# Chunked attention of the first block: both heads of a pair in one step, in two halves of TensorE's array

**Profiler page.** The page is one execution under the profiler, slowest core; times in us unless marked ns, Lnnn a source line. Parts: engine busy times, 40 slices in busy tenths (PEclk is TensorE's granted clock), DMA queues, the critical chain, the costliest instruction groups (busy, mean ns, idle before and its releaser), DMA issues.

```text
span 2766.1 us, 34610 instructions
## 1 busy us (share of the span) xinstructions
PE 2733.6 (99%) x12666; PEld 2208.7 (80%) x12666; DVE 1554.4 (56%) x3210; ACT 1034.5 (37%) x1341; POOL 393.5 (14%) x114
## 2 busy tenths in 40 slices
PE   8999999999999999999999999999999999999998
PEld 6666888888876678888888888888888888888886
DVE  4456411113987886569998666666534444444444
ACT  4545322214345654332223444544422222222223
POOL 0000455542000002433444000000000000000000
PEclk9999999999999999999999999999999999999999
DMA  4111222222211112223343354444556555555553
GB/s 178 46 46 46 92 92 106 95 93 102 94 61 62 47 61 97 102 107 122 143 153 137 122 214 181 168 166 175 215 211 206 188 191 201 184 195 199 182 198 105
DMA packets 120591, 372.14 MB, mean 135 GB/s; under 512 B 6976, under 2 KB 72640, under 8 KB 91584
## 3 DMA queue, kind: packets, MB, share of 16 engines
q1 hardware_dynamic: 117968, 333.74, 34.2%
q10 hardware_dynamic: 2016, 35.33, 3.3%
q0 software_dynamic: 528, 2.10, 0.2%
HBM read 301.93 MB, written 69.21 MB: 134 GB/s over the span
## 4 chain that ended last, share of the span: by engine, by line
PE 85%; DVE 12%; issue 2%; ACT 1%; DMA 0%; DVEq 0%; POOL 0%; POOLq 0%; SPq 0%; ACTq 0%
PE ps L1010 25%; PE ps L1012 25%; PE ps L1011 25%; PE ps L1513 4%; DVE cand_t L2114 1%; DVE cand_t L2110 1%; DVE z L1863 1%; PE ps L1295 1%; PE ps L1183 1%; PE ps L1207 1%; DVE sel L2116 1%; DVE topi L2076 1%; DVE topi L2086 1%; DVE sc L2079 1%; DVE sel L2119 1%
## 5 line engine op out<-in xcount | busy, mean ns | idle before, releaser
L1010 PE MATMUL ps<-hh,wh 128*128 128x512 f32 x1968 | 786.8, 400 | 8.8 <-DVE wl L1606 8.8
L1011 PE MATMUL ps<-hl,wh 128*128 128x512 f32 x1968 | 768.5, 391 | 0.0
L1012 PE MATMUL ps<-hh,wl 128*128 128x512 f32 x1968 | 768.4, 390 | 0.0
L519 ACT ACTIVATE wh<-raw 128x2048 fp32r<-128x2048 f32 x217 | 415.2, 1914 | 763.0 <-PE ps L1012 761.7
L2143 DVE TENSOR_TENSOR wl<-raw,wh 128x2048 fp32r<-128x2048 f32 x101 | 231.7, 2294 | 435.8 <-ACT wh L519 435.8
L1010 PEld LDWEIGHTS ps<-hh,wh 128*128 128x128 f32 x1968 | 370.6, 188 | 105.7 <-issue 23.3
L1012 PEld LDWEIGHTS ps<-hh,wl 128*128 128x128 f32 x1968 | 370.6, 188 | 79.0
L1011 PEld LDWEIGHTS ps<-hl,wh 128*128 128x128 f32 x1968 | 371.1, 189 | 75.1 <-issue 2.6
L1010 PE MATMUL ps<-gah,wh 128*128 128x512 f32 x1024 | 398.3, 389 | 0.0
L1011 PE MATMUL ps<-gal,wh 128*128 128x512 f32 x1024 | 398.3, 389 | 0.0
L1012 PE MATMUL ps<-gah,wl 128*128 128x512 f32 x1024 | 398.3, 389 | 0.0
(11 more groups left out here) (247 smaller groups left out, 3038.7 us busy)
## 6 DMA issues: line engine op xcount, KB each, us to landing
raw<-in_w_slots SPq DMA_DIRECT2D x217, 1024.0 KB, 4.8
a_spill<-ast SPq DMA_DIRECT2D x64, 512.0 KB, 2.6
gate_table<-stage ACTq DMA_DIRECT2D x8, 4096.0 KB, 13.0
at<-a_spill SPq DMA_DIRECT2D x64, 512.0 KB, 5.9
tt<-gate_table SPq DMA_DIRECT2D x64, 512.0 KB, 6.9
xT<-in_x SPq DMA_DIRECT2D x4, 512.0 KB, 7.6
bt<-in_rel_tiles POOLq DMA_DIRECT2D x1, 2048.0 KB, 11.0
out<-pf SPq DMA_DIRECT2D x5, 256.0 KB, 2.9
```

The costliest lines, as they stand in the source:

```text
L519: act.activation(wh[:, b, :], raw[:, b, :], ACT.Copy).then_inc(sem("w_hi"), 1)
L1010: nc.tensor.matmul(bank, whi, xhi, start=start, stop=False)
L1011: nc.tensor.matmul(bank, whi, xlo, start=False, stop=False)
L1012: return nc.tensor.matmul(bank, wlo, xhi, start=False, stop=stop)
```

**Timings so far.**

| what | value |
|---|---|
| time, median of 3 runs | 2766.84 us (2765.68 to 2767.86) |
| the profiled execution | 2767.93 us, span 2766.1 us |
| TensorE matmul busy | 2733.6 us (99%) |
| TensorE weight loads busy | 2208.7 us (80%) |
| VectorE, ScalarE, GpSimd busy | 1554.4 us (56%), 1034.5 us (37%), 393.5 us (14%) |
| granted TensorE clock, mean | 0.997 |
| scores of the chunked stage (L1183), first and last start | 124.3 and 250.6 us |
| values of the chunked stage (L1207), last start | 261.0 us |
| ScalarE's copy of the transposed weights (L691) waited for TensorE, 120 to 285 us | 52.8 us, 27 times |
| VectorE's bias addition (L1704) waited for TensorE, 120 to 285 us | 26.2 us, 15 times |
| TensorE's values waited for that copy, 120 to 285 us | 0.9 us, once |

**Reference program.**

```python
def chunked_relpos_attention(q, k, v, rel_bias):
    qc = (q * d ** -0.5).reshape(b, h, nc, CHUNK, d)
    ...
    scores = jnp.einsum('bhcqd,bhckd->bhcqk', qc, kb)
    p = jnp.arange(CHUNK)[:, None]
    m = jnp.arange(BAND)[None, :]
    rel = jnp.clip(N_PREV_CHUNKS * CHUNK + p - m, -REL_CLIP, REL_CLIP) + REL_CLIP
    bias = rel_bias[:, rel]
    scores = jnp.where(valid, scores + bias[None, :, None], -jnp.inf)
    probs = jax.nn.softmax(scores, axis=-1)
    return jnp.einsum('bhcqk,bhckd->bhcqd', probs, vb)

def first_block(x, ...):
    proj = rmsnorm(x, attn_norm_w) @ w_in
    y_sb = stick_breaking_attention(q_a, k_a, v_a)
    y_ch = chunked_relpos_attention(rmsnorm(q_b), rmsnorm(k_b), v_b, rel_bias)
    y_cv = short_conv_mixer(g_b, g_c, x_c, conv_w)
    y = group_rmsnorm(concat(y_sb, y_ch, y_cv), out_norm_w)
    x = x + y @ w_out
    ...
```

**Patch.** A step is now a pair of heads: 16 steps in 19 beats. The two score matmuls of a step use the two row halves of the array (partitions 0 to 63 and 64 to 127 of the inputs) and write banks 0 and 1; the value matmuls of the two heads alternate between output partitions 0 to 63 and 64 to 127 (two column halves). The banks of the scores (0 and 1), those of the transposes (2 and 3) and the copied weights `cpt` now hold one step where they held two, and the exponential writes in place into `csc`, which has two buffers. Bias addition, maximum and copy take both heads in one instruction. The projection's chunks go to 18 beats instead of 34, and the norms, the splits and the convolution move to other beats; group 4 now stands ahead of group 6, and both are split behind the last beat.

```diff
@@ -38,8 +38,7 @@
 SWA_PAIRS = 8
 PAIRS_PER_KV = 4
 
-STEPS = 2 * NT
-CH_STEPS = CH_PAIRS * STEPS
+CH_STEPS = CH_PAIRS * NT
 CH_BEATS = CH_STEPS + 3
 
 ORDER1 = [z + p for p in range(SB_PAIRS) for z in (QA, KA, VA)]
@@ -51,7 +50,7 @@
 COVER, TAIL = 9, 5
 SB_CHUNKS = 2 * SB_PAIRS * (COVER + TAIL)
 CH_CHUNKS = (Z1_TILES - OPEN_TILES) * KD - SB_CHUNKS
-CH_DENSE = 34
+CH_DENSE = 18
 
 
 def done_in1(z):
@@ -73,15 +72,16 @@
     return [OPEN_TILES + c // KD for c in beat_chunks(n) if c % KD == KD - 1]
 
 
-HEAD_NORMS = {QB: 0, KB: 1, QB + 1: 2, KB + 1: 3, QB + 2: 6, KB + 2: 7, QB + 3: 9, KB + 3: 10}
-GROUP_NORMS = {0: 4, 1: 5, 2: 8, 3: 11, 6: 12, 4: 13, 5: 14, 7: 15}
-GROUP_ORDER = [0, 1, 2, 3, 6, 4, 5, 7]
-GROUP_BEAT = {3: 0, 5: 1, 14: 2, 22: 3, 29: 6, 30: 4}
-SPLIT_BEAT = {26: 0, 27: 1, 28: 2, 32: 3, 33: 6, 34: 4}
-HEAD_BEAT = {7: QB + 2, 9: KB + 2, 15: QB + 3, 17: KB + 3}
-VALUE_BEAT = {1: 1, 12: 2, 20: 3}
+HEAD_NORMS = {QB: 0, KB: 1, QB + 1: 2, KB + 1: 3, QB + 2: 6, KB + 2: 7, QB + 3: 8, KB + 3: 9}
+GROUP_NORMS = {0: 4, 1: 5, 2: 10, 3: 11, 4: 12, 6: 13, 5: 14, 7: 15}
+GROUP_ORDER = [0, 1, 2, 3, 4, 6, 5, 7]
+GROUP_BEAT = {2: 0, 3: 1, 9: 2, 12: 3, 16: 4, 17: 6}
+SPLIT_BEAT = {13: 0, 14: 1, 15: 2, 17: 3}
+HEAD_BEAT = {4: QB + 2, 5: KB + 2, 7: QB + 3, 8: KB + 3}
+VALUE_BEAT = {1: 1, 6: 2, 10: 3}
 BANK5 = ["t0", "t1", 0, 1, "v0", 2, 3, "v1", 4, 5, 6, 7, "v2", 8, 9, 10, "v3", 11, 12, 13, 14, 15]
-CONV_BEAT = {25: (0, 0, 2), 26: (0, 2, 4), 27: (0, 4, 5), 34: (1, 0, 5)}
+CONV_BEAT = {13: (0, 0, 2), 14: (0, 2, 5), 18: (1, 0, 5)}
+
 
 
 
@@ -221,10 +221,11 @@
         vst = esb("vst", [P, 2, NT, P], stack=one)
         ab = esb("ab", [P, NT, S], stack=one)
         cvst0 = esb("cvst0", [P, NT, P], stack=one)
-        cstat = esb("cstat", [P, 2, 4], stack=one)
+        cstat = esb("cstat", [P, 2, 8], stack=one)
         cvst = (cvst0, vst[:, 0, :, :])
 
-        csc, cpr, cpt = (z1[:, 2 * i:2 * i + 2, :] for i in range(3))
+        csc = (z1[:, 0:2, :], z1[:, 2:4, :])
+        cpt = z1[:, 4:6, :]
         hn = tmp
         one.close()
 
@@ -679,20 +680,21 @@
 
                 r, w = n % 2, (n % NT + 1) * P
                 act.wait_ge(sem("ch_m"), n + 1)
-                act.activation(cpr[:, r, 0:w], csc[:, r, 0:w], ACT.Exp, bias=cstat[:, r, 0:1], accum_out=cstat[:, r, 1:2]
-                               ).then_inc(sem("ch_e"), 1)
+                for e in range(2):
+                    act.activation(csc[r][:, e, 0:w], csc[r][:, e, 0:w], ACT.Exp, bias=cstat[:, r, e:e + 1],
+                                   accum_out=cstat[:, r, 2 + e:3 + e]).then_inc(sem("ch_e"), 1)
 
             def turned_weights(n):
 
-                r, w = n % 2, (n % NT + 1) * P
+                w = (n % NT + 1) * P
                 act.wait_ge(sem("ch_t"), n + 1)
-                if n >= 2:
-                    act.wait_ge(sem("ch_o"), n - 1)
-                act.activation(cpt[:, r, 0:w], ps[:, 2 + r, 0:w], ACT.Copy).then_inc(sem("ch_pt"), 1)
+                if n:
+                    act.wait_ge(sem("ch_o"), n)
+                act.activation(cpt[:, :, 0:w], ps[:, 2:4, 0:w], ACT.Copy).then_inc(sem("ch_pt"), 1)
 
             def heads_out(p):
 
-                act.wait_ge(sem("ch_o"), STEPS * p + STEPS)
+                act.wait_ge(sem("ch_o"), NT * p + NT)
                 act.activation(yT[:, SB_PAIRS + p, :], ps[:, 4, :], ACT.Copy).then_inc(sem("ch_y"), 1)
 
             def group_high(j):
@@ -702,14 +704,14 @@
 
             g = 8
             for n in range(CH_BEATS):
-                if n >= STEPS + 3 and (n - 3) % STEPS == 0:
-                    heads_out((n - 3) // STEPS - 1)
+                if n >= NT + 3 and (n - 3) % NT == 0:
+                    heads_out((n - 3) // NT - 1)
                 if n == 0:
                     sb_out(1)
+                if 0 <= n - 3 < CH_STEPS:
+                    turned_weights(n - 3)
                 if 0 <= n - 2 < CH_STEPS:
                     weights(n - 2)
-                if 0 <= n - 3 < CH_STEPS:
-                    turned_weights(n - 3)
                 if n - 1 in GROUP_BEAT:
                     norm_read(GROUP_NORMS[GROUP_BEAT[n - 1]])
                 if n - 1 in HEAD_BEAT:
@@ -717,7 +719,7 @@
                 if n - 1 in VALUE_BEAT:
                     p = VALUE_BEAT[n - 1]
                     if p >= 2:
-                        act.wait_ge(sem("ch_o"), STEPS * (p - 1))
+                        act.wait_ge(sem("ch_o"), NT * (p - 1))
                     values_turned(f"v{p}", 3 + p, cvst[p % 2][:, :, :] if p % 2 == 0 else cvst[1])
                 if n + 1 in GROUP_BEAT:
                     group_square(GROUP_BEAT[n + 1])
@@ -727,13 +729,15 @@
                     high(g, g % 2)
                     g += 1
                 if n in SPLIT_BEAT:
-                    act.wait_ge(sem("ch_sc"), min(n, CH_STEPS - STEPS if n < CH_STEPS else CH_STEPS))
+                    act.wait_ge(sem("ch_sc"), CH_STEPS - NT if n < CH_STEPS else CH_STEPS)
                     group_high(SPLIT_BEAT[n])
             assert g == FIRST["out1"] + 2
             heads_out(CH_PAIRS - 1)
             group_square(5)
+            group_high(4)
             norm_read(14)
             group_square(7)
+            group_high(6)
             group_high(5)
             norm_read(15)
             group_high(7)
@@ -1175,37 +1179,41 @@
 
             def scores(n):
 
-                p, e, i = n // STEPS, n // NT % 2, n % NT
-                h = slice(HD * e, HD * e + HD)
+                p, i = n // NT, n % NT
                 pe.wait_ge(sem("hn_ap"), HEAD_NORMS[KB + p] + 1)
-                if n >= 2:
-                    pe.wait_ge(sem("ch_s"), n - 1)
-                nc.tensor.matmul(ps[:, n % 2, 0:(i + 1) * P], z1[h, QB + p, i * P:i * P + P], z1[h, KB + p, 0:(i + 1) * P],
-                                 start=True, stop=True).then_inc(sem("ch_sc"), 1)
+                if n:
+                    pe.wait_ge(sem("ch_s"), n)
+                for e in range(2):
+                    h = slice(HD * e, HD * e + HD)
+                    last = nc.tensor.matmul(ps[:, e, 0:(i + 1) * P], z1[h, QB + p, i * P:i * P + P],
+                                            z1[h, KB + p, 0:(i + 1) * P], start=True, stop=True)
+                last.then_inc(sem("ch_sc"), 1)
 
             def turn(n):
 
-                pe.wait_ge(sem("ch_p"), n + 1)
-                if n >= 2:
-                    pe.wait_ge(sem("ch_pt"), n - 1)
-                for b in range(n % NT + 1):
-                    last = nc.tensor.transpose(ps[:, 2 + n % 2, b * P:b * P + P], cpr[:, n % 2, b * P:b * P + P], ident)
+                pe.wait_ge(sem("ch_p"), 2 * n + 2)
+                if n:
+                    pe.wait_ge(sem("ch_pt"), n)
+                for e in range(2):
+                    for b in range(n % NT + 1):
+                        last = nc.tensor.transpose(ps[:, 2 + e, b * P:b * P + P], csc[n % 2][:, e, b * P:b * P + P], ident)
                 last.then_inc(sem("ch_t"), 1)
 
             def values(n):
 
-                p, e, i = n // STEPS, n // NT % 2, n % NT
-                h = slice(HD * e, HD * e + HD)
+                p, i = n // NT, n % NT
                 pe.wait_ge(sem("ch_pt"), n + 1)
-                if n % STEPS == 0:
+                if i == 0:
                     pe.wait_ge(sem("b5"), BANK5.index(f"v{p}") + 1)
                     if p:
                         pe.wait_ge(sem("ch_y"), p)
                     else:
                         pe.wait_ge(sem("sb_y"), SB_PAIRS)
                 for b in range(i + 1):
-                    last = nc.tensor.matmul(ps[h, 4, i * P:i * P + P], cvst[p % 2][:, b, h],
-                                            cpt[:, n % 2, b * P:b * P + P], start=(b == 0), stop=(b == i))
+                    for e in range(2):
+                        h = slice(HD * e, HD * e + HD)
+                        last = nc.tensor.matmul(ps[h, 4, i * P:i * P + P], cvst[p % 2][:, b, h],
+                                                cpt[:, e, b * P:b * P + P], start=(b == 0), stop=(b == i))
                 last.then_inc(sem("ch_o"), 1)
 
             for n in range(CH_BEATS):
@@ -1698,21 +1706,25 @@
 
             def shifted(n):
 
-                i, r = n % NT, n % 2
+                p, i, r = n // NT, n % NT, n % 2
                 w = (i + 1) * P
                 dve.wait_ge(sem("ch_sc"), n + 1)
-                dve.scalar_tensor_tensor(csc[:, r, 0:w], ps[:, r, 0:w], SCALE, bt[:, n // NT, (3 - i) * P:S], ALU.mult,
-                                         ALU.add).then_inc(sem("ch_s"), 1)
+                if n >= 2:
+                    dve.wait_ge(sem("ch_t"), n - 1)
+                dve.scalar_tensor_tensor(csc[r][:, :, 0:w], ps[:, 0:2, 0:w], SCALE, bt[:, 2 * p:2 * p + 2, (3 - i) * P:S],
+                                         ALU.mult, ALU.add).then_inc(sem("ch_s"), 1)
                 dve.wait_ge(sem("ch_s"), n + 1)
```

(13 more changed lines are left out.)

**Estimate beforehand.** The prediction took TensorE to set the pace from about 124 to 261 us. Savings of 12, about 11 and 1 to 3 us, about 25 gross, less 8 of waits, gave 17 us net: 2749 us, range 2740 to 2759 us.

**Outcome.** Change in run time: -0.46%.

The changed kernel takes 2753.82 us (median of 6 runs, 2752.57 to 2755.31), against 2766.47 us before (6 runs): a ratio of 0.9954 with a 95% interval of 0.9941 to 0.9967, so 12.65 us or 0.46% faster. The profiled executions are 15.2 us apart (2767.93 and 2752.71 us, spans 2766.1 and 2750.9 us), since that of before is a long one of its kernel and that of after a short one; sums from the two traces are set against 15.2 us.

The account below looks back on a forecast made before the run.

Parts of the forecast that it names:

- TensorE sets the pace there: From about 124 to 261 us TensorE's instructions start back to back; the change is worth what leaves its row, less new waits.
- Column halves: Value passes of the chunked stage: both heads of a pair run beside each other, 24.4 us falls to about half, 12 us saved.
- Row halves: Scores of the chunked stage, 25.7 us: two heads in two banks expected to overlap too, about 11 us more saved.
- Fewer groups of transposes and fewer changes of shape: Chunked stage: the 15.7 us of transposes stay, but half as many groups save 1 to 3 us of seams, an estimate.
- Single buffers and a full VectorE: Chunked stage: single-buffered scores, weights and copy, long chain, weight splits; 1 to 2 us waiting in about five beats, 5 to 8 us.
- The end of the stage: VectorE does two group splits and a 2.29 us weight split first, output group 5 comes late: 1 to 2 us more.
- The sum: Whole kernel: about 25 us gross saving less 8 us of losses, or 17 us net; 2749 us predicted.
- The other side: No row overlap (11 us less saved), 1 us or more lost in each of 19 beats: near 2774 us; slower, chance 0.03.

**Why the prediction was right, and where it missed.**

**The outcome.** The kernel became 12.65 us faster (2766.47 to 2753.82 us), because two matmuls on different halves of TensorE's array run at the same time. The stage is bound by TensorE, so the halved time is won time: with the two heads' scores taken apart by one chunk and all else left, the kernel took 2766.64 us, 12.8 us more; with the values taken apart, 2765.71 us, 11.9 us more. Each alone takes away nearly the whole gain. Added to 2753.82 us they give an estimate of 2778.5 us for pairing without any overlap, above the time before. Some 6 us of it may be the added changes of shape: 31 chunks put between, at about 0.1 us on the way in and 0.1 us on the way out, an estimate from the distances of starts in the traces. By this estimate the new step structure by itself earns nothing.

**TensorE sets the pace there, so what leaves it counts: right.** The chunked stage, to the first output matmul, went from 136.9 to 117.0 us.

**Column halves save 12 us on the values: right.** It was read from the second block, where eight passes for two heads took 0.67 us against 1.09 us for one head here. The time with value passes under way fell from 24.4 to 12.2 us.

**Row halves save about 11 us on the scores: right, but it was a guess.** No pair of row halves stood back to back in the trace of before. Measured: 25.7 to 13.0 us, a saving of 12.7 us.

**Fewer groups of transposes and fewer changes of shape save 1 to 3 us: right in size, as far as the sums can tell.** By their groups the transposes went from 15.7 to 12.2 us and the projection's chunk starts from 39.0 to 37.6 us, 4.9 us together. But neighbouring groups overlap, and such sums count the overlap twice: TensorE's busy time in the stage as a whole fell by 27.4 us, which leaves 2.5 us beside the 24.9 us of scores and values. The Trainium skill (TensorEngine Tiling (Array Packing), "Key Properties") says that a change of the tiling mode drains TensorE. The trace agrees that something is lost there: behind scores, the second matmul of a chunk started 0.34 us after the first, against 0.23 us elsewhere in the chunks. The same 0.34 us stands behind a plain wait of TensorE in the output projection (253.25 to 253.59 us), where the shape doesn't change, so it looks like the price of any start from an empty array.

**Single buffers and a full VectorE cost 5 to 8 us in the stage: the size was right, and the mechanism was wrong for most of it.** TensorE's idle time in the stage rose by 7.5 us (0.7 to 8.2 us). The prediction blamed the single score banks, the long chain of a beat and the 2.29 us weight splits in VectorE's order. But VectorE was idle ahead of the bias addition 13 times, 34.2 us in all, waiting for transposes. The exponential now works in place, which ties up a buffer of scores from the bias addition to the transposes; there are two, so the addition of one step must wait for the transposes of the step two before it. Those stand at the end of TensorE's beat, ahead of the next scores, which wait for the addition because they need its banks. Seven of TensorE's nine waits for the addition are of this kind, 5.8 us. A third buffer alone, with the banks and VectorE's order as they were, removed these seven and brought the kernel to 2746.42 us, 7.4 us less. Two waits of 0.3 and 1.7 us stayed: there VectorE came to the addition straight from other work, a weight split among it. That is the mechanism that was forecast; it cost 2.0 us in two beats, and not 1 to 2 us in each of five. That the total fell into the forecast's 5 to 8 us is luck.

**The end of the stage costs 1 to 2 us: the right mechanism, undersized.** The output projection took 3.2 us longer in the trace. With the weight split put back ahead of the group splits, the last output matmul came 2.1 us earlier and TensorE's idle there fell from 2.1 to 0.2 us. The other 1.1 us were not taken apart.

**The sum.** About 25 less 8, or 17 us, was forecast (from 2766.84 us that is 2749.8 us, put down as 2749 us). The traces show 27.4 less 7.5, less 3.2, less 1.4 farther on and 0.1 ahead of the stage, or 15.2 us; the medians show 12.65 us. The gain was put 2.4 us too low and the losses about 4 us too low, nearly all of that behind the stage, and the two errors partly cancelled. Of the last 1.4 us, TensorE's one wait for the selected experts grew from 1.3 to 3.1 us, in code that the change doesn't touch. It was 3.1 us in every kernel with the change, the four altered ones too; why stays open.

**The other side.** For a slower kernel the row halves had not to overlap, and every beat had to wait a microsecond. They did overlap (2766.64 us without it), and 9 waits came to 7.8 us.

**What to carry to other kernels.**

Where a stage is bound by TensorE and its matmuls use 64 rows or 64 output columns, put two of them that use different halves directly behind one another: one chunk of other work in between lost the whole gain. With more than a few passes to a head, issue them in turns. When buffers are merged to make room for such a pair, write down for each buffer who frees it and where in the order that stands: a buffer freed at the end of a beat and needed at its start puts the writer's duration on the path, while the writer's engine looks idle. Here it cost 0.35 to 1.48 us in seven of sixteen steps: 1.2 us and more where nothing stood between the transposes and the next scores, less or nothing where other matmuls did. And when filler work is moved on a helping engine, see which last small result now stands behind a long instruction.

**What was not expected of the hardware.**

Two halves overlap even when the passes are not issued in turns, but not without limit. Four passes of one head and then four of the other (second block, before) took 0.67 us, and eight issued in turns took 0.66 us. But eight of one head and then eight of the other took 1.58 us (the last step, in the kernel with the values taken apart), where sixteen in turns took 1.09 us. In that trace the second head's first pass started 0.49 us after the first head's first, when only the last three of its eight had yet to start. What sets this limit was not tried. Overlapped passes cost next to nothing extra: two heads' widest scores took 1.13 us where one head's took 1.12 us, in float32 with its two passes per matmul.
